# Longer runs of seven-product pairs in a split-precision down product, and the last norm's weights multiplied in elsewhere

## The diff under test

A half becomes: body 0, seven pairs, bodies 1 and 2, seven pairs, body 3 (`RUNS, RUN_PAIRS = 2, 7`; four bodies, 28 pairs in both halves instead of 24). `pair_before` becomes the index `RUN_PAIRS - 1`. 28 sets of sums are made, seven in the mixer: heads 0 to 2 make two, the second one between the splits of the next head's key group, with its loads and its store put among the weight groups. The up product makes 21 in 21 iterations. GpSimd's product goes to a buffer of its own, `xg`, in slots of `act` that the pairs have left, and starts when three units of body 1 (row 0) or 2 (row 1) of the second half have been used; it is cut into operations of 512 columns. The squares of the first columns move from between run and body to between bodies 1 and 2.

```diff
-RUNS, RUN_PAIRS = 4, 3
+RUNS, RUN_PAIRS = 2, 7
...
-MIX_SUMS = 1
+LAST_BODY = 0, 2
+MIX_SUMS = 2
...
+        xg = act[:, RING + 3 * PAIR_SLOTS:RING + 3 * PAIR_SLOTS + ROWS * RING, :].rearrange("p (r k) n -> p r (k n)", r=ROWS)
...
+            def load_next_head(i):
+                g0 = i * MIX_GROUPS + 3
+                load_group(g0 + 3, in_v, i * COLS + (COL_V + COLS))
+                store_sums(i * MIX_SUMS, *mixer_pair(i, 0))
+                load_group(g0 + 4, in_v, i * COLS + (COL_Q + COLS))
+                load_for_sums(*mixer_pair(i, 1))
+                load_group(g0 + 5, in_v, i * COLS + (COL_K + COLS))
+                def second_set(s):
+                    if s == 1:
+                        store_sums(i * MIX_SUMS + 1, *mixer_pair(i, 1))
+                load_o(i + 1, second_set)
...
                 load_pairs(half, 0)
-                with sp.Fori(1, RUNS) as run:
-                    load_body(run + g0, w_down, run * RUN_TILES, half, nth_pair(half, run, -2))
-                    load_pairs(half, run)
-                load_body(g0 + RUNS, w_down, RUNS * RUN_TILES, half, nth_pair(half, RUNS, -2))
-                for b in range(RUNS + 1, DOWN_BODIES):
-                    load_body(g0 + b, w_down, FT + (b - DOWN_BODIES) * RING, half)
+                load_body(g0 + 1, w_down, RUN_TILES, half, nth_pair(half, 0, RUN_PAIRS - 1))
+                load_body(g0 + 2, w_down, FT - 2 * RING, half)
+                load_pairs(half, 1)
+                load_body(g0 + 3, w_down, FT - RING, half, nth_pair(half, 1, RUN_PAIRS - 1))
...
-                        prepare_body(act, run + (g0 + 1), run * RUN_SLOTS + RUN_SLOTS, nth_pair(half, run, RUN_PAIRS - 2))
...
+                    for i in range(RUN_PAIRS):
+                        pair_hi(half, 0, i)
+                    prepare_body(act, g0 + 1, RUN_SLOTS, nth_pair(half, 0, RUN_PAIRS - 1))
+                    if half == 1:
+                        warm_sqrt(A4)
+                        for r in range(ROWS):
+                            squares(A4, r, 0, V4)
+                    prepare_body(act, g0 + 2, ACT_SLOTS - 2 * RING)
+                    for i in range(RUN_PAIRS):
+                        pair_hi(half, 1, i)
+                    prepare_body(act, g0 + 3, ACT_SLOTS - RING, nth_pair(half, 1, RUN_PAIRS - 1))
                     pairs_copy(half)
...
-                    did(act_fn(xn[:, r, cols], xn[:, r, cols], scale=small[:, RSTD + r:RSTD + r + 1]), A4, f"y{r}_{n}")
+                    did(act_fn(xn[:, r, cols], xg[:, r, cols], scale=small[:, RSTD + r:RSTD + r + 1]), A4, f"y{r}_{n}")
...
-                    split_units(g0 + 5)
+                    for s in range(RING):
+                        split_units(g0 + 5, [s])
+                        if s == 0:
+                            dve.wait_ge(t_stored, i * (32 * MIX_SUMS) + 32)
+                        if s < T_SUMS:
+                            weight_sum(i * MIX_SUMS + 1, s)
...
-            pool.wait_ge(s_used, S_STEPS * 2 * PAIRS)
             for r in range(ROWS):
                 after(pool, A4, f"sq{r}_0")
-                did(nc.gpsimd.tensor_tensor(xn[:, r, 0:HALF], xres[:, r, 0:HALF], gfin[:, 0:HALF], ALU.mult), L4, f"xg{r}")
+                pool.wait_ge(unit_used, (G_DOWN + DOWN_BODIES + r + 1) * RING + (RING + 3))
+                for n in range(2):
+                    cols = slice(n * BANK, (n + 1) * BANK)
+                    ins = nc.gpsimd.tensor_tensor(xg[:, r, cols], xres[:, r, cols], gfin[:, cols], ALU.mult)
+                did(ins, L4, f"xg{r}")
```

More of the change, by code:

```diff
@@ L301, in mixer_pair @@
         def mixer_pair(i, m):
[L303 removed]
+            return 1, m, i
         up_pairs = [(half, run, i) for half in range(2) for run in range(RUNS) for i in range(RUN_PAIRS)]
@@ L419, in load_pair @@
                 if i == 1:
-                    g = run + (G_DOWN + half * DOWN_BODIES)
+                    g = LAST_BODY[run] + (G_DOWN + half * DOWN_BODIES)
                     sp.wait_ge(lo_ready, g * RING + (RING + 2))
@@ L438, in _, with load_o, load_xr_gr @@
             wx_v = wx.rearrange("(i b) k j -> i k b j", b=2)
-            def load_head(i, last):
-                g0 = i * MIX_GROUPS + 3
[L443 to L456, removed]
+            def load_o(i, behind=None):
+                load_group(i * MIX_GROUPS + 3, in_v, i * COLS + COL_O, behind)
+                sp.wait_ge(pe_step, E1.after("lru", i - 1))
+                for n, view in enumerate((wa_v, wx_v)):
+                    sp.dma_start(lru_w[:, :, n, :], view[bass.ds(i, 1)].rearrange("i k b j -> k (i b) j")).then_inc(lru_w_landed, 16)
+            def load_xr_gr(i):
+                g0 = i * MIX_GROUPS + 3
+                load_group(g0 + 1, in_v, i * COLS + COL_XR)
+                load_for_sums(*mixer_pair(i, 0))
+                load_group(g0 + 2, in_v, i * COLS + COL_GR)
+            def load_next_head(i):
[9 more added lines that the diff above has]
+                load_o(i + 1, second_set)
             load_x(0, COLS, x_first_landed)
@@ L1236, in down @@
                     g0, tiles = G_DOWN + half * DOWN_BODIES, 2 * KT + half * DOWN_BODIES * RING
-                    def run_of_pairs(run):
-                        for i in range(RUN_PAIRS):
-                            pair_lo(half, run, i)
-                        split_body(act, run + (g0 + 1), run * RUN_SLOTS + RUN_SLOTS, run * RING + (tiles + RING))
                     if half == 1:
@@ L1246, in down @@
                             add_residual(V4, ED, G_DOWN, DOWN_BODIES, r, 0)
-                    run_of_pairs(0)
-                    with dve.Fori(1, RUNS) as run:
-                        run_of_pairs(run)
+                    for i in range(RUN_PAIRS):
+                        pair_lo(half, 0, i)
+                    split_body(act, g0 + 1, RUN_SLOTS, tiles + RING)
+                    split_body(act, g0 + 2, ACT_SLOTS - 2 * RING, tiles + 2 * RING)
+                    for i in range(RUN_PAIRS):
+                        pair_lo(half, 1, i)
+                    split_body(act, g0 + 3, ACT_SLOTS - RING, tiles + 3 * RING)
                     pairs_out(half)
-                    for b in range(RUNS + 1, DOWN_BODIES):
-                        split_body(act, g0 + b, ACT_SLOTS + (b - DOWN_BODIES) * RING, b * RING + tiles)
                     if half == 0:
@@ L1654, in down @@
                         pair(half, 0, i, opens=i == 0)
-                    with pe.Fori(1, RUNS - 1) as run:
-                        body(where, run)
-                        for i in range(RUN_PAIRS):
-                            pair(half, run, i)
-                    body(where, RUNS - 1)
+                    body(where, 1)
+                    body(where, 2)
                     for i in range(RUN_PAIRS):
-                        pair(half, RUNS - 1, i, closes=i == RUN_PAIRS - 1)
-                    for b in range(RUNS, DOWN_BODIES - 1):
-                        body(where, b)
+                        pair(half, 1, i, closes=i == RUN_PAIRS - 1)
                     if half == 0:
```

20 lines of the change are left out of this document (5 added, 15 removed).

## The program it belongs to

```
n1   = rmsnorm(x, norm_mix_g)
proj = n1 @ w_in                      # 2048 x (4*1024 + 8 + 2*1024)
mix  = concat(mlstm(q,k,v,o,i,f), rglru(x_r, g_r))
x    = x + mix @ w_out                # 2048 x 2048
n2   = rmsnorm(x, norm_ffn_g)
gate, up = split(n2 @ w_up)           # 2048 x (2*5632)
gate = causal_dwconv(gate, ffn_conv_w, ffn_conv_b)
x    = x + (silu(gate) * up) @ w_down # 5632 x 2048
y    = rmsnorm(x, norm_final_g)
```

## Where the time went without the edit

| | |
|---|---|
| median of three executions | 1117.73 us |
| the profiled execution | 1117.37 us |
| its span, first to last instruction | 1115.6 us |
| TensorE busy | 1102.3 us (99%), 5950 matmuls |
| DVE busy | 856.5 us (77%) |
| ACT busy | 616.9 us (55%) |
| GpSimd busy | 48.7 us (4%) |
| mean rate of transfers | 253 GB/s |
| mean granted TensorE clock | 0.997 |

### Profiler output for the unedited kernel

The page is one execution under the profiler, slowest core; times in us unless marked ns, Lnnn a source line. Parts: engine busy times, 40 slices in busy tenths (PEclk is TensorE's granted clock), DMA queues, the critical chain, the costliest instruction groups (busy, mean ns, idle before and its releaser), DMA issues.

```text
span 1115.6 us, 16918 instructions
## 1 busy us (share of the span) xinstructions
PE 1102.3 (99%) x5950; PEld 949.9 (85%) x5950; DVE 856.5 (77%) x1124; ACT 616.9 (55%) x794; POOL 48.7 (4%) x44
## 2 busy tenths in 40 slices
PE   9999999999999999999999999999999999999996
PEld 8888888888888888888888888888888888888884
DVE  6777586685875687788788777877887788897887
ACT  7656475564755564444444444444444577758773
POOL 0100000000000000000000000000000000000001
PEclk9999999999999999999999999999999999999998
DMA  8876767767565478898888988998898798869982
GB/s 259 243 231 195 216 188 220 222 192 223 170 225 199 155 227 269 261 295 290 286 270 292 298 276 267 295 294 268 271 301 262 250 339 287 304 243 338 319 297 89
DMA packets 183845, 282.37 MB, mean 253 GB/s; under 512 B 8908, under 2 KB 151504, under 8 KB 180608
## 3 DMA queue, kind: packets, MB, share of 16 engines
q1 hardware_dynamic: 182784, 279.61, 78.0%
q0 software_dynamic: 448, 1.78, 0.5%
q10 hardware_dynamic: 576, 0.53, 0.1%
HBM read 254.62 MB, written 27.27 MB: 253 GB/s over the span
## 4 chain that ended last, share of the span: by engine, by line
PE 95%; DVE 1%; DMA 1%; ACT 1%; issue 1%; SPq 0%; DVEq 0%; ACTq 0%
PE ps L1452 42%; PE ps L1454 21%; PE ps L1587 17%; PE ps L1636 9%; PE ps L1449 2%; PE ps L1450 1%; DMA xres<-x_dram 1%; PE ps L1563 1%; DMA raw<-w_down_dram 0%; ACT xn L530 0%; PE ps L1435 0%; PE ps L1414 0%; PE ps L1537 0%; DVE aT L865 0%; ACT w L530 0%
## 5 line engine op out<-in xcount | busy, mean ns | idle before, releaser
L1452 PE MATMUL ps<-xT,w 128*128 128x512 f32 x2048 | 715.4, 395 | 0.2 <-DVE w L859 0.2
L1454 PE MATMUL ps<-xT,w 128*128 128x256 f32 x2048 | 569.4, 278 | 0.0
L859 DVE TENSOR_TENSOR w<-raw,w 128x1024 fp32r<-128x1024 f32 x340 | 415.2, 1238 | 186.6 <-ACT w L530 185.4
L530 ACT ACTIVATE w<-raw 128x1024 fp32r<-128x1024 f32 (+3 forms) x373 | 386.9, 1053 | 303.4 <-PE ps L1454 156.5
L1452 PEld LDWEIGHTS ps<-xT,w 128*128 128x128 f32 x2048 | 384.3, 188 | 89.7 <-issue 0.4
L1454 PEld LDWEIGHTS ps<-xT,w 128*128 128x128 f32 x2048 | 385.3, 188 | 0.2
L1587 PE MATMUL ps<-w,aT 128*128 128x512 f32 x864 | 198.2, 390 | 0.0
L1587 PEld LDWEIGHTS ps<-w,aT 128*128 128x128 f32 x864 | 161.9, 188 | 33.9 <-DVE aT L865 0.4
L1636 PE MATMUL ps<-s_w,s_act 128*128 128x512 f32 x336 | 79.5, 392 | 0.0
L1636 PEld LDWEIGHTS ps<-s_w,s_act 128*128 128x128 f32 x336 | 63.1, 188 | 13.7
L530 ACT ACTIVATE fs<-fc 128x512 f32<-128x512 f32 x22 | 13.9, 633 | 103.4 <-DVE fc L1297 103.4
(11 more groups left out here) (177 smaller groups left out, 630.9 us busy)
## 6 DMA issues: line engine op xcount, KB each, us to landing
raw<-w_up_dram SPq DMA_DIRECT2D x176, 512.0 KB, 5.7
raw<-w_in_dram SPq DMA_DIRECT2D x92, 512.0 KB, 4.1
s_raw<-w_down_dram SPq DMA_DIRECT2D x64, 512.0 KB, 8.0
sums<-s_raw SPq DMA_DIRECT2D x48, 512.0 KB, 6.8
raw<-w_down_dram SPq DMA_DIRECT2D x48, 512.0 KB, 5.9
raw<-w_out_dram SPq DMA_DIRECT2D x32, 512.0 KB, 4.4
s_raw<-sums SPq DMA_DIRECT2D x16, 1024.0 KB, 7.3
raw<-sums SPq DMA_DIRECT2D x8, 1024.0 KB, 7.4
```

What stands on the lines that cost most here:

```text
L530: return sc.activation(out_, in_, fn, **kw)
L859: v.tensor_tensor(w[:, s, :, 1, :], raw[:, s, :].rearrange("p (c n) -> p c n", c=CH), w[:, s, :, 0, :], ALU.subtract).then_inc(lo_ready, 1)
L1452: mm(full, w[:, s, c, 0, cut], xT[:, kt, :, :].rearrange("p a n -> p (a n)"), start=kt == 0, stop=False)
L1454: ins = mm(rest, w[:, s, c, 1, cut], xT[:, kt, 0, :], start=False, stop=kt == KT - 1)
```

## Forecast, written ahead of the run

The prediction took TensorE to bound the kernel, 99% busy, with DVE having 2.1 us of slack in the down product. Losses of 18.3 us less 2.6 gained gave +15.7 on 1117.4, forecast 1133.3 us, range 1121 to 1141.

## On the chip

Slower: a run takes 0.81% more time than it did.

The changed kernel takes 1127.22 us in the median of four executions (1126.34 to 1129.67), the kernel before, run beside it, 1118.15 (1117.3 to 1119.42). The ratio is 1.0081, with a 95% interval of 1.0063 to 1.0099: 9.1 us slower. The profiled execution took 1126.34 us with a span of 1124.5, 8.9 more than the 1115.6 of before.

A forecast was written before the change was run, and what follows sets the result against it.

The forecast's parts named there:

- Removed: Down product, both halves: 14 pairs and 4 bodies per half instead of 12 and 5 save 12 matmuls, 2.6 us.
- A run of seven: Down product: the sums loop through one buffer, 11.0 us against TensorE's 9.58, loses 0.9 us, in the third run 1.7.
- Run ends: Bodies behind runs: waiting for pair 6 delays weight loads and ACT's rounding; 1.5 to 3.2 us each, taken as 3.15.
- Boundary: Between the halves: TensorE waits for DVE's pair sums and the next body's first unit, 0.8 us.
- Tail: Behind the last run, ending at E: first residual at E + 13.3, 3.65 us later; the moved product's gain is eaten.
- Sum: Whole kernel: 18.3 us lost, 2.6 gained, net +15.7 us.
- GpSimd at nothing: Second half's bodies: the moved product holds DVE some 2 us each, covered, so 0; without cover up to 0.9.
- Mixer and up product at nothing: Mixer's extra sums and the later first down-body loads after the up product are covered: 0, at worst 1 us.
- Rival 1: Down product's runs: transfers are the bound, 3 us lost in a run; net +20 to +27, about 1140; chance 0.18.
- Rival 2: Down product: runs hold pace, only the stricter wait costs, 1.5 us per run end; +3.9, about 1121.5; chance 0.18.
- Rival 3: Down product: TensorE's clock falls after each of four stalls; +6, about 1139; chance 0.05.
- Rival 4: Down product and tail: matmuls and GpSimd's 3.1 us go, waiting for pair 6 costs nothing; about 1113; chance 0.03.

The follow-up runs named there:

- the repeated execution: The changed kernel unaltered, run once more on another chip: 1128.71 us, ratio 1.0091.
- pair 5: The changed kernel with bodies behind a run waiting for index RUN_PAIRS - 2 instead of RUN_PAIRS - 1: 1119.27 us; again on another chip, source of the second profile, 1118.86.
- pair 5 and split sums: The changed kernel with bodies waiting for index RUN_PAIRS - 2 and each pair's sums load split into two of 512 KB: 1115.01 us, ratio 0.9962.
- the early release: The changed kernel with bodies waiting for index RUN_PAIRS - 2 and both rows of GpSimd's product released in body 1 of the second half: 1119.10 us, ratio 1.0005.
- the third experiment: The kernel before with GpSimd's product alone moved, to `xg`, released in bodies 2 and 3 of the second half: 1114.70 us, ratio 0.9966.

## Afterwards

### Why the prediction was right or wrong

The direction and the mechanism held, and 1127.2 lies in the range, but the forecast of +15.7 us was 6.6 too high. Step by step:

- **Removed.** 12 matmuls at 0.227 us, 2.6: held. Pairs and bodies cost 4.76 to 4.81 and 10.9 us wherever nothing waits.
- **A run of seven.** Foreseen 0.9, 0.9, 1.7, 0.9, in all 4.4; measured 0.57, 0.82, 1.52, 1.30, in all 4.2, and 5.4 in the repeated execution. By the medians splitting the load at the same bytes gave back 3.7 and 4.3 us, as the loop says. Two things in it were off. The losses don't lie in the last pair alone but wherever a landing comes late. And they differ between executions of one kernel: the first run lost 0.45 in one profile with pair 5 and 1.75 in another.
- **Run ends.** This is the term that was mis-sized: 3.15 us at each of three run ends was foreseen, 1.34 to 1.56 measured. The cause, the stricter wait, is shown: with pair 5 the waits vanish, and in the kernel before the same wait brings them in. The term had the weights landing 5.9 us after their issue, a median taken where pair loads run beside them. Behind the wait for pair 6 nothing runs beside them, and they took 4.9 in the median, in runs of three 4.7. The issue stood at 920.12, 1 us before the last pair on TensorE, so they had landed by 924.7, before the pair's end. Rounded and split they were ready at 927.04, hardly later than ACT's release by pair 6 makes the tile ready, and the gap came to the lower end that I had given, 1.5 us. Which of the two waits, SP's or ACT's, would cost how much by itself no run tested: the edit with pair 5 loosens both. So the landing in my term was taken from rows of another state of the queue.
- **Boundary.** 0.8 foreseen, 0.75 measured; 1.6 in the repeated execution.
- **Tail.** The last run's end was put at 3.65 us through the first residual at E + 13.3. It came at E + 11.4, 1.8 later than before, because the gap was 1.4 instead of 3.15. That the gain of the moved product would be eaten was right, but the wait isn't alone in it. With the product moved alone the first residual comes 6.6 us after the run's end, with seven pairs and the looser wait 8.4, with the stricter wait 11.4. So the wait takes 3.1 us and the long run, behind which DVE is later, another 1.8. TensorE's last matmul ends 2.0 us after the first residual's start (1114.39), 1.4 before, and the chain that ended last runs over DVE in both.
- **Sum.** Three run ends by 1.7 each and the tail by 1.9 make 7.0 us too much; 0.45 at the start of the kernel, which I don't ascribe to the change, goes the other way.
- **GpSimd at nothing.** Wrong in size as well, though it cost little. The price given without cover, up to 0.9 us, was too low: DVE is held 2.0 us in pair 1 of the last run in the second profile with pair 5, and that run lost 1.5 us more than with the early release. In the first profile of the same kernel it lost nothing. Only 3 units of body 2 had to be used for the release, and 6.77 us of GpSimd reach well into the run. I had placed it "within the two bodies" and had not put its end against the run's start.
- **Mixer and up product at nothing.** Held. From GpSimd's second product of the first head to that of the fourth it is 216.3 us in both, an iteration of the up product takes 22.18 in both, and no new wait of TensorE shows there.
- **Rival 1, transfers the bound:** refuted. A run goes at full pace at 313 GB/s. The demand of 383 GB/s was that of a pair without end; a run has two pairs in its places when it starts, and 33.5 us at 313 GB/s are 10.5 MB, less than six pairs of 1.835. The Trainium skill, DMA: Bandwidth & Descriptors, Where 436 GB/s comes from, gives about 358 GB/s as one core's share of HBM. The runs went above it for longer than single microseconds. This is a window of the changed kernel (us, TensorE busy, clock, DMA share, GB/s):

```profile
940.00:950.00 10.00, 10.00 (x46) 1.00 1.00 388
```

With pair 5 and split sums the transfers moved 376 GB/s over 20 us (904 to 924), in a run that lost nothing. So neither 358 nor the 344 of this rival was a limit here; where the page and the windows differ, the windows decide.

- **Rival 2, only the stricter wait:** its price for a run end, 1.5 us, was the true one, for a reason it named (body loads within 5 us). Its other half, no loss in the runs, was false by 4.2 us. The truth lies between it and my forecast.
- **Rival 3, the clock falls:** not in the changed kernel, whose waits in the down product are 1.3 us at the longest. The granted clock stayed at 1.00, the level of 2.4 GHz, through the wait of 1.27 us (windows of TensorE):

```profile
926.00:927.00 1.00, 0.25 (x2) 1.00 0.99 320
927.00:928.00 1.00, 0.48 (x2) 1.00 0.68 266
```

But what the prediction gave against this rival is refuted: "my stalls of 3.2 us are shorter" than what the clock needs. In the kernel before with the stricter wait it fell during one of 2.92 us. Had the waits been the 3.15 us of my forecast, the clock could well have fallen behind each, and by that case have cost TensorE an estimated 3.6 us apiece. The Trainium skill, TensorE: Matmul & The Clock Gate, The HAM clock gate, has the clock halved after an idle stretch; the 2.92 us agree with it.
- **Rival 4, faster:** the count in the code was the pair that I read. What it describes is roughly what comes with pair 5, though that gives 1119 and not 1113: the losses in the runs stay, and in the tail the first residual comes 1.3 us earlier than before instead of 3.0.

What stays open: why plain weights land late in the first run in some executions and not in others (ACT waits 1.8 and 0.9 us for them, at 912.16 and 917.66 in the second profile with pair 5; the loop of the prediction is one of sums and doesn't cover that), and the 4 us in the up product of one profile. That the 28 pairs bring anything beside the moved product isn't shown: 1115.01 and 1114.23 against 1114.70 is no difference. The profiles say where the 2.6 us of the 12 matmuls go: 1.8 are lost again in the tail, behind the last run of seven, and 1.1 to 1.2 in the runs, even with split sums.

### What to carry to other kernels

Price a transfer by landings in the traffic that it will meet: a wait that makes a load late can also make it alone in the queue, and quick. When runs of work over two buffers get longer, compare a loop (free, issue, landing, preparing: 11.0 us here) with what the consumer needs for two turns (9.58), as short runs hide the difference and long ones pay it. Wait for the last user of the buffers you are going to write and for no later one; here that one index was worth 8 to 10 us, and the 3.0 us that a moved product gained in the tail went under in it.

### What the runs showed of the hardware

TensorE's clock fell to 0.50 during an idle stretch of 2.92 us and stayed there for some 9 us of work. It did not fall in waits up to 1.9 us (before 923.10 in the kernel with pair 5 and the early release). After the last matmul it stood at 1.00 for 4 us in the earlier trace rows, which had made me think that a stall of 3 us was safe; in the second profile with pair 5 it fell 2 us after it (0.60 from 1108.0 to 1108.5, the last matmul ended at 1106.1). So idle stretches of the same length don't always end alike.

A load of 512 KB landed in 4.9 us in the median when the other loads had stopped, and in 6.0 to 6.9 among loads of sums, from 5.6 to 8.5 in one execution. A sums load of 1 MB took 4.9 to 9.7 us in the changed kernel.

DVE operations with two operands in SBUF are held while GpSimd multiplies: 0.42 us became 2.61 and 2.05, 1.08 became 1.80 to 2.00, two together 3.47 and 4.57 instead of 2.35, 1.22 became 3.40, and 1.75 became 2.86. The addition of a PSUM operand beside GpSimd, at 1097.28 in the earlier trace rows, took its usual 0.68. Two GpSimd operations of 1024 columns took 5.54 us beside DVE in the earlier trace rows and 4.86 with the stricter wait, and none of the single splits was held longer than about 2.2. The Trainium skill, SBUF — State Buffer, SBUF: two separate sides, calls the shared ports an exclusive lock: whichever of the two engines starts first keeps them for its whole instruction, and only DVE operations with two SBUF inputs (or in a two-port mode) are concerned. The traces agree with both halves of it. GpSimd pays too: two operations of 512 columns took 2.89 us in the quiet place that the third experiment gave them, and 6.77, from the start of the first to the end of the second, beside DVE's parts.
